# Two normalisations of a four-layer kernel: VectorE makes the diagonals of x ahead of the second pair's outputs and sums, merged items one place ahead, the first layer's roots in front of its splits

### What does this kernel compute?

```python
# first_block, per layer l
h = rmsnorm(x, g_mix[l])
p = h @ w_in[l]
...
x = x + (g_sb * y_sb + g_fx * y_fx) @ w_out[l]
h = rmsnorm(x, g_ffn[l])
...
# second_block, per layer l (xc, the context, in the same way while l is not the last)
o = merge_branches(y_ml, y_ga, y_na, zg, w_branch[l], w_out[l])   # sum(gates * proj) @ w_out
x = x + ga1 * rms_norm(o, g_post_mix[l])
f = conv_ffn(modulate(rms_norm(x, g_pre_ffn[l]), sh2, sc2), w_up[l], conv_w[l], conv_b[l], w_down[l])
x = x + ga2 * rms_norm(f, g_post_ffn[l])
```

### What does the change do?

In the first layer's first norm ScalarE and VectorE make the roots and diagonals before they split the first two weight units, and ScalarE runs one square root of a constant at the start. In `mixed_out` the merged pieces of the first half get fixed places. Where a segment has four tiles, VectorE makes the reciprocals and diagonals of tiles 0 and 1 between the steps of the second pair; weighing, root and addition of the second pair move in between the pieces of the turn of tiles 0 and 1 (`last_pair`, `add_output`), and so do the roots of tiles 2 and 3 on ScalarE. One gain row is copied from PSUM to SBUF. The diff, without lines that only pass arguments on:

```diff
-            spread(first, units_of(under))
+            for k, place in enumerate([(0, 1), (1, 0)] if tiles == TT else [(0, 1), (0, 3), (1, 0), (1, 0)]):
+                under.ride.setdefault(place, []).append((first, k))
...
-                turn_norm([0], lambda s: g_mix, None, Y_AT, by=["act", "dve"], ready=[(x_loaded, 16 * TT)] * TT)
+                turn_norm([0], lambda s: g_mix, None, Y_AT, by=["act", "dve"], ready=[(x_loaded, 16 * TT)] * TT, starts=True)
...
-            took(o_squared=nq, og=nq, o_added=nq // TT, o_inverse=0 if nq == TT else 1)
+            took(o_squared=nq, og=nq, o_added=nq // TT, o_inverse=0 if nq == TT else 1, gains_saved=0 if nq == TT else 1)
...
+        last_gain = view(FREE + 4096, NT)
...
+            nc.scalar.activation(rms[:, 28:29], eps[:, :], ACT.Sqrt)
...
+            def square_last_pair(seg, b):
+
+                act.wait_ge(o_squared, seg.gains.at["o_squared"] + seg.tiles - 1)
+                at = O_SUM + seg.tiles - 2
+                nc.scalar.activation(seg.spare[:, 0, :], ps[:, b, :], ACT.Square, accum_out=rms[:, at:at + 1]).then_inc(o_halfway, 1)
+                for t in range(TT):
+                    token_root(seg.turn, t)
+                settled(nc.scalar.activation(seg.spare[:, 1, :], ps[:, b + 1, :], ACT.Square, accum_out=rms[:, at + 1:at + 2]))
+                for t in range(2):
+                    ins = nc.scalar.activation(rms[:, O_ROOT + 2 + t:O_ROOT + 3 + t], rms[:, at + t:at + t + 1], ACT.Sqrt, scale=1.0 / D,
+                                               bias=rms[:, O_FIRST + 2 + t:O_FIRST + 3 + t])
+                ins.then_inc(o_squared, 1)
...
+                        if seg.tiles > TT:
+                            act.wait_ge(gains_made, seg.gains.at["gains"] + 1)
+                            nc.scalar.activation(last_gain, ps[:, 7, :], ACT.Copy).then_inc(gains_saved, 1)
...
                     if q == 1 and i == 1:
-                        for t in range(TT):
-                            token_root(seg.turn, t)
+                        square_last_pair(seg, b)
+                        return
                     square_outputs(seg, q, i, [ps[:, b + t, :] for t in range(2)], True)
...
             def turn(st):

-                if st.follows.first:
+                if st.follows.first and not st.starts:
                     for j in range(AHEAD):
                         split(st.follows, 0, j)
                 outputs = st.seg is not None and not st.seg.paced
                 if outputs:
                     square_rest(st.seg, 0)
                 for n, s in enumerate(st.sides):
-                    if not (n == 0 and st.seg is not None and st.seg.paced and st.seg.tiles > TT):
+                    if n == 0 and not (st.seg is not None and st.seg.paced and st.seg.tiles > TT):
                         for t in range(TT):
                             token_root(st, TT * s + t)
-                    if outputs and n == 0 and st.seg.tiles > TT:
-                        square_rest(st.seg, 1)
+                    if st.starts:
+                        split(st.follows, 0, 0)
                     for c in range(0, DC, 2):
                         i = n * DC + c
                         if st.shift is not None:
                             value(st, i + 1)
                         upper(st, i)
                         upper(st, i + 1)
+                        if c == 0 and st.starts:
+                            split(st.follows, 0, 1)
+                        if n == 0 and c == 0 and outputs and st.seg.tiles > TT:
+                            square_rest(st.seg, 1)
+                        if n == 0 and c >= 4 and len(st.sides) > 1:
+                            token_root(st, TT + c // 2 - 2)
                     if n == 0:
                         for j in range(AHEAD, st.follows.early):
                             split(st.follows, 0, j)
...
+                if seg.gains.dst is None and i and q:
+                    return last_gain.unsqueeze(1).to_broadcast([P, 2, NT])
                 if seg.gains.dst is None:
                     return ps[:, 4 + 2 * i + q:5 + 2 * i + q, :].to_broadcast([P, 2, NT])
...
             def finish_outputs(seg, it):

-                pairs, n = seg.tiles // 2, seg.gains.at["o_added"]
+                add_pair(seg, 0)
+                weigh_pair(seg, 0)
+                for t in range(TT):
+                    update(seg, t, rest_of(seg))
+
+            def add_pair(seg, i):
+
                 b = 4 * ((FB + 1) % 2)
-                rest = rest_of(seg)
-                for i in range(pairs):
-                    o = seg.o[:, 2 * i:2 * i + 2, NT:D]
-                    nc.vector.tensor_tensor(o, ps[:, b + 2 * i:b + 2 * i + 2, :], o, ALU.add).then_inc(o_added, 1)
-                    dve.wait_ge(o_added, n + i + 1)
-                    if i == pairs - 1:
-                        dve.sem_inc(seg.sig.results_saved, 1)
-                    nc.vector.tensor_tensor(rest[:, 2 * i:2 * i + 2, :], o, gain_row(seg, i, 1), ALU.mult).then_inc(og_done, 1)
-                    if i:
-                        outer_inverse(seg)
-                        continue
-                    for t in range(2):
-                        update(seg, 2 * i + t, rest)
+                o = seg.o[:, 2 * i:2 * i + 2, NT:D]
+                nc.vector.tensor_tensor(o, ps[:, b + 2 * i:b + 2 * i + 2, :], o, ALU.add).then_inc(o_added, 1)
+                dve.wait_ge(o_added, seg.gains.at["o_added"] + i + 1)
+                if i == seg.tiles // 2 - 1:
+                    dve.sem_inc(seg.sig.results_saved, 1)
+
+            def weigh_pair(seg, i):
+
+                if i:
+                    dve.wait_ge(gains_saved, seg.gains.at["gains_saved"] + 1)
+                o = seg.o[:, 2 * i:2 * i + 2, NT:D]
+                nc.vector.tensor_tensor(rest_of(seg)[:, 2 * i:2 * i + 2, :], o, gain_row(seg, i, 1), ALU.mult).then_inc(og_done, 1)
+
+            def last_pair(seg, t):
+
+                if not seg.paced:
+                    (add_pair, weigh_pair)[t](seg, 1)
+                    return
+                h, n, first = seg.uses[1][1]
+                if t == 0:
+                    dve.wait_ge(o_halfway, seg.gains.at["o_halfway"] + seg.tiles)
+                else:
+                    dve.wait_ge(o_squared, seg.gains.at["o_squared"] + seg.tiles)
+                nc.vector.tensor_tensor(seg.o[:, 2 + t, NT:D], ps[:, 2 * h + t, :], gain_row(seg, 1, 1), ALU.mult).then_inc(og_done, 1)
+                if t:
+                    dve.wait_ge(og_done, seg.gains.at["og"] + 2 * seg.tiles)
+                    dve.sem_inc(half_saved[h], 1)
...
+                    if q == 1 and i == 1:
+                        return
                     at = q * (seg.tiles // 2) + i
                     dve.wait_ge(gains_saved, seg.gains.at["gains_saved"] + 1)
                     for t in (1, 0):
@@ -1618,8 +1669,6 @@
                     if q == 1 and i == 0 and seg.tiles > TT:
                         for t in range(TT):
                             update(seg, t, None)
-                    if q == 1 and i == 1:
-                        outer_inverse(seg)
...
                 if st.follows.first:
                     dve.wait_ge(params_loaded, PARAMS)
+                    token_sums(st)
+                if st.follows.first and not st.starts:
                     for j in range(AHEAD):
-                        if j == 0:
-                            token_sums(st)
                         split(st.follows, 0, j)
                 if st.seg is not None and st.seg.paced and st.seg.tiles == TT:
                     for t in range(TT):
                         update(st.seg, t, None)
-                if st.seg is not None and st.seg.tiles > TT:
-                    dve.wait_ge(o_inverse, st.seg.gains.at["o_inverse"] + 1)
-                    for t in range(TT, st.seg.tiles):
-                        add_output(st.seg, t, None if st.seg.paced else rest_of(st.seg))
+                pair = st.seg is not None and st.seg.tiles > TT
                 for n, s in enumerate(st.sides):
                     for t in range(TT):
                         root(st, TT * s + t)
+                        if pair and n == 0 and t == 0:
+                            last_pair(st.seg, 0)
+                    if st.starts:
+                        split(st.follows, 0, 0)
                     if st.xn:
                         dve.sem_inc(inverse_done, 1)
                     for c in range(0, DC, 2):
@@ -2138,6 +2188,15 @@
                                 make(st, i + 2)
                         lower(st, i)
                         lower(st, i + 1)
+                        if c == 0 and st.starts:
+                            split(st.follows, 0, 1)
+                        if pair and n == 0 and c == 0:
+                            last_pair(st.seg, 1)
+                        if pair and n == 0 and c in (2, 4):
+                            if c == 2:
+                                outer_inverse(st.seg)
```

(14 more changed lines are left out.)

### What did one profiled run look like?

One profiled execution on the slowest core, in us unless ns is written; L12 is line 12 of the kernel. 1 busy time (PEld: TensorE's weight loads), 2 busy tenths in 40 slices (PEclk: granted clock), 3 DMA queues, 4 the chain that ended last, 5 costly groups with the idle time before them and its releaser, 6 DMA issues.

```text
span 2956.6 us, 40705 instructions
## 1 busy us (share of the span) xinstructions
PE 2781.0 (94%) x14700; PEld 2199.6 (74%) x14700; DVE 1777.8 (60%) x2624; ACT 1478.7 (50%) x2344; POOL 39.9 (1%) x50
## 2 busy tenths in 40 slices
PE   7999999998799999899999999899999799989998
PEld 6667777766688888777776667677777577667887
DVE  4656665655688888544455544664564446455776
ACT  5535565553567767433334343553453434444654
POOL 0000000000000000000000100000000010000000
PEclk9999999999899999999999999999999899999999
DMA  6436885443699999321231212354453234333564
GB/s 210 129 101 185 258 250 184 128 136 107 217 320 310 333 314 308 122 80 51 79 89 51 75 58 79 102 163 127 136 171 100 59 99 121 93 97 104 146 183 143
DMA packets 352396, 444.82 MB, mean 150 GB/s; under 512 B 19569, under 2 KB 197873, under 8 KB 352225
## 3 DMA queue, kind: packets, MB, share of 16 engines
q1 hardware_dynamic: 349792, 435.44, 46.9%
q0 software_dynamic: 2144, 6.74, 0.7%
q10 hardware_dynamic: 288, 0.36, 0.0%
HBM read 441.43 MB, written 1.05 MB: 150 GB/s over the span
## 4 chain that ended last, share of the span: by engine, by line
PE 48%; ACT 4%; DVE 4%; issue 3%; PEldq 0%; ACTq 0%; DVEq 0%
PE ps L2219 12%; PE ps L2260 10%; PE ps L2232 6%; PE ps L2273 5%; PE ps L2264 3%; PE ps L2573 1%; PE ps L2207 1%; PE ps L2280 1%; PE ps L2556 1%; ACT w_hi L987 1%; PE ps L2463 1%; PE ps L2593 1%; PE ps L2418 1%; DVE att L1967 1%; PE ps L2562 1%
## 5 line engine op out<-in xcount | busy, mean ns | idle before, releaser
L1463 DVE TENSOR_TENSOR w_lo<-raw,w_hi 128x1024 fp32r<-128x1024 f32 (+1 forms) x674 | 800.2, 1200 | 577.0 <-ACT w_hi L987 488.8
L987 ACT ACTIVATE w_hi<-raw 128x1024 fp32r<-128x1024 f32 (+1 forms) x674 | 687.5, 1034 | 346.6 <-PE ps L2232 151.9
L2260 PE MATMUL ps<-w_hi,h_hi 128*128 128x512 f32 (+1 forms) x992 | 406.9, 412 | 21.6 <-DVE h_lo L1881 14.0
L2260 PE MATMUL ps<-w_hi,h_lo 128*128 128x512 f32 (+1 forms) x992 | 383.3, 389 | 0.0
L2219 PE MATMUL ps<-h_hi,w_hi 128*128 128x256 f32 (+1 forms) x1008 | 299.2, 322 | 7.5 <-DVE arena L1491 3.7
L2273 PE MATMUL ps<-w_lo,h_hi 128*128 128x512 f32 (+1 forms) x992 | 300.6, 387 | 0.0
L2219 PE MATMUL ps<-h_lo,w_hi 128*128 128x256 f32 (+1 forms) x1008 | 296.5, 319 | 0.0
L2260 PEld LDWEIGHTS ps<-w_hi,h_hi 128*128 128x128 f32 x992 | 189.9, 191 | 62.2 <-DVE h_lo L1881 16.3
L2219 PEld LDWEIGHTS ps<-h_hi,w_hi 128*128 128x128 f32 x1008 | 192.1, 191 | 35.3 <-ACT w_hi L987 11.2
L2232 PE MATMUL ps<-w_hi,act_hi 128*128 128x512 f32 x528 | 216.1, 409 | 0.5 <-ACT w_hi L987 0.5
L2273 PEld LDWEIGHTS ps<-w_lo,h_hi 128*128 128x128 f32 x992 | 184.9, 190 | 40.5
(11 more groups left out here) (286 smaller groups left out, 4329.1 us busy)
## 6 DMA issues: line engine op xcount, KB each, us to landing
raw<-in_w_in SPq DMA_DIRECT2D x196, 512.0 KB, 3.6
raw<-in_w_mod SPq DMA_DIRECT2D x96, 512.0 KB, 4.6
raw<-in_w_up SPq DMA_DIRECT2D x88, 512.0 KB, 4.0
raw<-in_w_gu_exp SPq DMA_DIRECT2D x64, 512.0 KB, 5.3
arena<-in_w_gu_exp SPq DMA_DIRECT2D x64, 512.0 KB, 5.0
arena<-in_w_gu_exp SPq DMA_DIRECT2D x64, 384.0 KB, 3.9
arena<-in_w_dn_exp SPq DMA_DIRECT2D x48, 512.0 KB, 6.3
raw<-in_w_gu_dense SPq DMA_DIRECT2D x44, 512.0 KB, 5.0
```

The lines of the kernel that those rows point to most:

```text
L987: nc.scalar.activation(w_hi[:, half, 0:n], place[:, 0:n], ACT.Copy).then_inc(seg.sig.hi_ready, 1)
L1463: nc.vector.tensor_tensor(w_lo[:, half, 0:n], place[:, 0:n], w_hi[:, half, 0:n].bitcast(F32), ALU.subtract).then_inc(seg.sig.lo_ready, 1)
L2260: ins = mm(ps[:, 2 * h + p % 2, 0:width], x[:, k + c, p * P:(p + 1) * P], wh[:, c * width:(c + 1) * width], start=opens and c == 0 and x i ...
```

### How fast was the old version?

| | |
|---|---|
| time, median of 3 runs | 2953.33 us (2951.13 to 2954.88) |
| the profiled execution: its time, its span | 2958.39 us, 2956.6 us |
| mean granted TensorE clock | 0.975 of full speed |
| TensorE busy | 2781.0 us, 94% of the span |
| VectorE busy | 1777.8 us, 60% |
| ScalarE busy | 1478.7 us, 50% |
| HBM traffic | 441.43 MB read, 150 GB/s over the span |

### What did the forecast say?

The prediction took TensorE, busy for 94% of the span, to set the end. Its earlier starts, 5.5 + 4.5 + 3.5 + 2 = 15.5 us, were to bring the kernel to 2938 us, range 2931 to 2946.

### Did it help?

Change in run time: -1.0%.

The changed kernel takes 2922.77 us (median of 4 runs, 2914.48 to 2925.41) against 2953.69 us of the kernel before, a ratio of 0.9895 (95% interval 0.9882 to 0.9908): 31 us faster, where 15.5 us had been forecast.

A forecast was written before the change was run, and what follows sets the result against it.

The forecast's parts named there:

- The start: First layer's first norm: roots ahead of the weight splits let TensorE's first turn begin 5.5 us sooner.
- The merged pieces: Four places: moving the last piece of the first half one part ahead saves 4.5 us of TensorE's 14.0 us waits.
- The turns of four tiles: Two turns: making diagonals first starts TensorE 4.5 us sooner at each, of which 3.5 and 2 us stay.
- The give-back: Second pair's work, now between the splits of the two turns, loses 1 us at the first, 2.5 at the second.
- The way to a slower kernel: Both turns: second pair's operations hold up splits, TensorE stalls at every piece, ending near 2961 us; slower had chance 0.03.

### Why was the prediction wrong?

The direction was right and the time was not: 2938 us with a range of 2931 to 2946 was forecast, and 2922.77 us was measured. The main cause of the measured gain is the place of the merged pieces, on TensorE's and on VectorE's list together: moved alone the pieces took the kernel from 2952.81 to 2934.61 us, about 19 us by the ratio 0.9936, and with them alone put back the changed kernel was only 11 us faster than the kernel before instead of 31.

- **The start, forecast 5.5 us: right.** TensorE's first turn began at 8.77 us instead of 14.75, and the start alone brought about 6 us (ratio 0.998). It was kept to the end: nothing behind it took it back.
- **The merged pieces, forecast 4.5 us: the step that failed.** The prediction let the move hide one part of TensorE's matmuls at each of four places, a third of TensorE's 14.0 us of waits there. It did not look at VectorE's list, where the lower half of the last piece stood behind two saves of the last branch result, of 1.22 and 1.23 us. The move takes it ahead of them too. With the piece moved on TensorE and ScalarE but VectorE's order kept, nothing was gained (2952.6 us, a wait of 3.17 us instead of 2.74 at the first place); with VectorE's order alone changed the wait was 1.41 us instead of 2.74 and about 5 us were gained; with both it was 0.25 us or less and the idle time fell by 10 us. What the part of TensorE's work hides, 1.41 us down to 0.25 at three places and to nothing at the fourth, adds up to 4.9 us, near the forecast, but it comes only once VectorE's order no longer holds the piece back. So the term was under half of the idle time that went, and it left out the clock: about 19 us in all against 4.5.
- **The clock, not in the sum.** The prediction added up waits only. Three of the four waits of 2.74 us had half clock at their end or right behind them, and so cost more than their own length. The kernel with the merged pieces alone moved ran at a mean granted clock of 0.980 against 0.977. Span x (1 - clock), the time that half clock costs if TensorE is busy all through it, was 58.6 us there against 67.4 us: 9 us less, which with the 10 us of idle time is its gain of about 19 us. The changed kernel's four runs had 0.981 on average and 56.2 us: 11 us less. But half clock during a wait counts in this product too, and costs no work. Of the waits ahead of the two turns of four tiles 13.9 us lay at half clock in the trace before (mean clock 0.76 over 8.89 us, 0.63 over 13.07 us) and 4.7 us after (0.73 over 6.97 us, 0.50 over 0.91 us, none in the others). Half the difference, 4.6 us, went with the idle time; the other 6 to 7 us, with the 25 us of idle time, come near the 31 us that were measured. With the turns alone reordered the product fell by 5 us, about what this item gives.
- **The turns of four tiles, forecast 3.5 + 2 = 5.5 us: right in mechanism, too small.** The diagonals came first as forecast, the turns alone brought about 7 us (ratio 0.9975), and the idle time there fell by 8.6 us. The give-back had been put at 1 and 2.5 us. It was 1.4 us of waits for pieces at the first turn (0.65 + 0.76 us), and at the second only 0.17 us for a piece and 0.7 us for a weight unit split late: most of the extra work there fitted into what VectorE and ScalarE had free.
- **The way to a slower kernel**, stalls at every piece of the turns, did not happen: the longest waits for a piece were the 0.76 us at the first turn and the 0.17 us at the second.

What stays open is the exact size of the clock's share and where all of it comes from. The three stretches at half clock at merged places (3.4, 6.8 and 3.4 us in the trace before) are worth about half their length, 7 us at most, and single executions of one kernel differ: the 27 runs of the kernel before spread from 2944.37 to 2960.35 us with clocks of 0.974 to 0.981. And with VectorE's order alone changed, which left waits of 1.41 us, the kernel showed no half clock at these places in its one profile, yet no better clock on average (0.977 over 10 runs).

### What carries over to other kernels?

Follow a wait to the engine that ends it, and read what that engine did just before in its own list: here the piece was ready 1.36 us before VectorE turned to it. Its move ahead of two saves alone gained about 5 us, its move behind a part of TensorE's work alone gained nothing, and both together about 19 us. Count a wait of the engine that sets the end with the stretch behind it, since the matmuls after a wait may run at half clock. To judge changes of half a per cent where single runs spread by that much, compare medians of several runs and their mean clocks, not two profiles.

### What did the runs show of the hardware that had not been expected?

TensorE can fall to half clock behind a wait of 2.74 us, though not each time. At the four merged places the traces of five kernels have a wait of 2.74 to 3.36 us: the kernel before, the one with VectorE's lower half left late, the start alone changed, the turns alone reordered, and the changed kernel with the merged pieces put back. In 14 of these 20 cases the granted clock fell to half around or right after the wait: in 12 of 15 at three of the places, and at the fourth, near 1790 us, in 2 of 5, the kernel before not among them. In the three traces with waits of 1.41 us or less there (12 cases) it never did. The length of a wait does not settle it: in the trace before half clock also follows a wait of 1.90 us (ended at 1672.91 us; mean clock 0.51 from 1674.20 to 1677.70), and from 158.80 to 162.20 us the clock is at 0.50 with TensorE busy all the time and no wait since 128.80.

The Trainium skill's page "TensorE: Matmul & The Clock Gate" (section "HAM oscillation — how this bites in real kernels") describes a kernel whose waits for DMA, of about 3 to 5 us, throw TensorE back to half rate each time. In this case, behind waits of 2.74 to 3.36 us, it came back in most cases, not in all, and the mean over runs tells its cost better than one trace.
